# Per-head gate arithmetic ordered by stage across two column halves instead of half by half

### Which function is being tuned?

```python
q, zf, v, g, gate_b, gate_c, xin = jnp.split(x @ w_in, cuts, axis=-1)
zf = zf + b_f
logf = jnp.logaddexp(jnp.log(lb), jnp.log1p(-lb) + jax.nn.log_sigmoid(zf))
k = (1.0 - lb) * jax.nn.sigmoid(-zf)
q = jax.nn.silu(q)
# per chunk and head, b = cumulative sum of logf over the chunk's tokens
b = jnp.cumsum(gc, axis=2)
b_mid = b[:, :, mid:mid + 1]
b_last = b[:, :, -1:]
a = jnp.einsum('bhtk,bhsk->bhts', qc * jnp.exp(b - b_mid), kc * jnp.exp(b_mid - b))
o = (jnp.einsum('bhts,bhsv->bhtv', jnp.where(causal, a, 0.0), vc)
     + jnp.einsum('bhtk,bhkv->bhtv', qc * jnp.exp(b), S))
S = (jnp.exp(b_last[:, :, 0, :, None]) * S
     + jnp.einsum('bhsk,bhsv->bhkv', kc * jnp.exp(b_last - b), vc))
```

### What was edited?

Inside `head_elementwise` each step is done for both halves before the next step begins: two logarithms, two scans, the differences of both halves, two exponentials, two products. The small exponentials into `C1o`, `C2o` and `C2s` move behind the two products. In the query part the two exponentials, the two products, the next two exponentials and the next two products follow each other likewise. Operations, shapes, tiles and tracked dependencies are the same as before.

```diff
--- before.py
+++ after.py
@@ -621,42 +621,47 @@
             def head_elementwise(H, i):
                 h = 4 * H + i
                 T = lambda k, hf: ("t", k, hf)
+                HV = list(enumerate(HALVES))
                 (wv, wres), = ws.acquire(1)
                 banks = fm_block(wv, wres, 0, xnT, "xT", OWN_GROUPS)
                 evac_split(banks, lambda src, c0, c1, pres, hf: ACT(
                     tt[0][:, c0:c1], src, AF.Sigmoid, [pres, "cols"], [T(0, hf)], scale=-1.0, bias=bfneg[:, h:h + 1]))
-                for hf, (a0, a1) in enumerate(HALVES):
+                for hf, (a0, a1) in HV:
                     ACT(tt[1][:, a0:a1], tt[0][:, a0:a1], AF.Ln, [T(0, hf), "cols"], [T(1, hf)], scale=noml[:, h:h + 1], bias=1.0)
+                for hf, (a0, a1) in HV:
                     P.op("dve", lambda e, a0=a0, a1=a1: e.tensor_tensor_scan(
                         out=tt[2][:, a0:a1], data0=mask_own[:, a0:a1], data1=tt[1][:, a0:a1], initial=0.0, op0=ALU.mult, op1=ALU.add),
                         reads=[T(1, hf), "mask_own"], writes=[T(2, hf)])
-                    if hf == 0:
-                        bo = tt[2][:, OC:OC + 512].rearrange("p (c t) -> p c t", t=128)
-                        do = tt[1][:, OC:OC + 512].rearrange("p (c t) -> p c t", t=128)
-                        TT(do, bo, bo[:, :, 64:65].broadcast_to([128, 4, 128]), ALU.subtract, [T(2, hf)], [T(1, hf)])
-                        P.op("dve", lambda e: e.memset(tt[1][:, 0:2], 0.0), reads=[T(2, hf)], writes=[T(1, hf)])
-                        ACT(C2o[:, h, 0:4], bo[:, :, 127], AF.Exp, [T(2, hf)], ["C2o"])
-                        ACT(C1o[:, h, 0:4], do[:, :, 127], AF.Exp, [T(1, hf)], ["C1o"])
-                    else:
-                        bo = tt[2][:, OC + 512:OC + 1024].rearrange("p (c t) -> p c t", t=128)
-                        do = tt[1][:, OC + 512:OC + 1024].rearrange("p (c t) -> p c t", t=128)
-                        bs = smp3(tt[2]); dsm = smp3(tt[1])
-                        TT(do, bo, bo[:, :, 64:65].broadcast_to([128, 4, 128]), ALU.subtract, [T(2, hf)], [T(1, hf)])
-                        TT(dsm, bs, bs[:, :, 3:4].broadcast_to([128, 16, 4]), ALU.subtract, [T(2, hf)], [T(1, hf)])
-                        ACT(C2o[:, h, 4:8], bo[:, :, 127], AF.Exp, [T(2, hf)], ["C2o"])
-                        ACT(C1o[:, h, 4:8], do[:, :, 127], AF.Exp, [T(1, hf)], ["C1o"])
-                        ACT(C2s[:, h, :], bs[:, :, 3], AF.Exp, [T(2, hf)], ["C2s"])
+                bo0 = tt[2][:, OC:OC + 512].rearrange("p (c t) -> p c t", t=128)
+                do0 = tt[1][:, OC:OC + 512].rearrange("p (c t) -> p c t", t=128)
+                bo1 = tt[2][:, OC + 512:OC + 1024].rearrange("p (c t) -> p c t", t=128)
+                do1 = tt[1][:, OC + 512:OC + 1024].rearrange("p (c t) -> p c t", t=128)
+                bs = smp3(tt[2]); dsm = smp3(tt[1])
+                TT(do0, bo0, bo0[:, :, 64:65].broadcast_to([128, 4, 128]), ALU.subtract, [T(2, 0)], [T(1, 0)])
+                P.op("dve", lambda e: e.memset(tt[1][:, 0:2], 0.0), reads=[T(2, 0)], writes=[T(1, 0)])
+                TT(do1, bo1, bo1[:, :, 64:65].broadcast_to([128, 4, 128]), ALU.subtract, [T(2, 1)], [T(1, 1)])
+                TT(dsm, bs, bs[:, :, 3:4].broadcast_to([128, 16, 4]), ALU.subtract, [T(2, 1)], [T(1, 1)])
+                for hf, (a0, a1) in HV:
                     ACT(tt[3][:, a0:a1], tt[1][:, a0:a1], AF.Exp, [T(1, hf)], [T(3, hf)], scale=-1.0)
+                for hf, (a0, a1) in HV:
                     STT(ka[:, i, a0:a1], tt[0][:, a0:a1], oml[:, h:h + 1], tt[3][:, a0:a1], ALU.mult, ALU.mult,
                         [T(0, hf), T(3, hf), "cols"], [("ka", i)])
+                ACT(C2o[:, h, 0:4], bo0[:, :, 127], AF.Exp, [T(2, 0)], ["C2o"])
+                ACT(C1o[:, h, 0:4], do0[:, :, 127], AF.Exp, [T(1, 0)], ["C1o"])
+                ACT(C2o[:, h, 4:8], bo1[:, :, 127], AF.Exp, [T(2, 1)], ["C2o"])
+                ACT(C1o[:, h, 4:8], do1[:, :, 127], AF.Exp, [T(1, 1)], ["C1o"])
+                ACT(C2s[:, h, :], bs[:, :, 3], AF.Exp, [T(2, 1)], ["C2s"])
                 (wv, wres), = ws.acquire(1)
                 banks = fm_block(wv, wres, 0, xnT, "xT", OWN_GROUPS)
                 evac_split(banks, lambda src, c0, c1, pres, hf: ACT(
                     tt[0][:, c0:c1], src, AF.Silu, [pres], [T(0, hf)]))
-                for hf, (a0, a1) in enumerate(HALVES):
+                for hf, (a0, a1) in HV:
                     ACT(tt[3][:, a0:a1], tt[1][:, a0:a1], AF.Exp, [T(1, hf)], [T(3, hf)])
+                for hf, (a0, a1) in HV:
                     TT(qa[:, i, a0:a1], tt[0][:, a0:a1], tt[3][:, a0:a1], ALU.mult, [T(0, hf), T(3, hf)], [("qa", i)])
+                for hf, (a0, a1) in HV:
                     ACT(tt[3][:, a0:a1], tt[2][:, a0:a1], AF.Exp, [T(2, hf)], [T(3, hf)])
+                for hf, (a0, a1) in HV:
                     TT(qb[:, i, a0:a1], tt[0][:, a0:a1], tt[3][:, a0:a1], ALU.mult, [T(0, hf), T(3, hf)], [("qb", i)])
 
             def gla_half(H):
```

### Where does the old version spend its time?

The page is one execution under the profiler, slowest core; times in us unless marked ns, Lnnn a source line. Parts: engine busy times, 40 slices in busy tenths (PEclk is TensorE's granted clock), DMA queues, the critical chain, the costliest instruction groups (busy, mean ns, idle before and its releaser), DMA issues.

```text
span 2556.7 us, 31870 instructions; the slowest of 8 cores (2531.9 to 2556.7 us)
## 1 busy us (share of the span) xinstructions
PE 1917.4 (75%) x11868; PEld 1015.6 (40%) x12037; DVE 980.1 (38%) x1551; ACT 577.1 (23%) x1010; POOL 222.8 (9%) x159
## 2 busy tenths in 40 slices
PE   0465567688787996198347978999999999999933
PEld 0332354354335543087223333343443443443411
DVE  1745424305332162722843434314224224134154
ACT  1766513623355232200520000000000000000021
POOL 0000000001010110000420000000000000000023
PEclk9677789899898998599669999999999999999976
DMA  6333124635654556653055664544444443433311
GB/s 119 104 67 82 26 25 42 66 34 54 108 58 50 58 52 137 198 67 51 1 101 114 107 115 84 91 67 67 66 67 66 67 64 50 72 60 54 50 66 74
DMA packets 286493, 185.23 MB, mean 72 GB/s; under 512 B 85881, under 2 KB 275569, under 8 KB 281267
## 3 DMA queue, kind: packets, MB, share of 16 engines
q0 software_dynamic: 228896, 115.35, 36.0%
q1 hardware_dynamic: 57025, 67.40, 8.6%
q10 hardware_dynamic: 420, 0.43, 0.1%
HBM read 280.55 MB, written 17.97 MB: 117 GB/s over the span
## 4 chain that ended last, share of the span: by engine, by line
PE 59%; DVE 15%; ACT 11%; issue 7%; DMA 6%; DVEq 0%; ACTq 0%; POOLq 0%; POOL 0%; SPq 0%
PE ps L979 15%; PE ps L962 12%; PE ps L965 12%; PE ps L525 8%; ACT arC L274 6%; PE ps L878 5%; PE ps L542 5%; DVE arC L278 4%; DVE stt L443 3%; ACT L274 3%; DVE arA L278 2%; DMA arA<-sh 1%; DMA slots<-w_in 1%; DVE arC L289 1%; ACT arB L274 1%
## 5 line engine op out<-in xcount | busy, mean ns | idle before, releaser
L525 PE MATMUL ps<-arB,slots 128*128 128x512 bf16 (+1 forms) x2256 | 373.4, 324 | 50.3 <-ACT arC L274 29.2
L278 DVE TENSOR_TENSOR arC<-arC,ps 128x512 f32<-128x512 f32 (+1 forms) x416 | 268.8, 647 | 206.4 <-PE ps L979 123.7
L979 PE MATMUL ps<-slots,arA 128*128 128x512 bf16 (+1 forms) x987 | 274.3, 399 | 76.4 <-DVE arC L278 56.1
L274 ACT ACTIVATE misc<-ps 128x512 f32<-128x512 f32 (+1 forms) x152 | 73.8, 486 | 1040.2 <-PE ps L965 1038.4
L278 DVE TENSOR_TENSOR arA<-misc,ps 128x512 bf16<-128x512 f32 x132 | 70.2, 532 | 599.2 <-ACT misc L274 386.0
L525 PEld LDWEIGHTS ps<-arB,slots 128*128 128x128 bf16 x2304 | 178.8, 100 | 241.1 <-issue 70.0
L962 PE MATMUL ps<-arB,slots 128*128 128x512 bf16 (+1 forms) x1225 | 206.7, 320 | 35.4 <-DMA misc<-ln_b 19.4
L965 PE MATMUL ps<-arB,slots 128*128 128x512 bf16 (+1 forms) x1226 | 203.3, 315 | 1.2
L979 PEld LDWEIGHTS ps<-slots,arA 128*128 128x128 bf16 (+1 forms) x1008 | 87.8, 102 | 245.5 <-issue 190.3
L878 PE MATMUL ps<-slots,arA 128*128 128x256 bf16 (+1 forms) x1152 | 130.8, 277 | 60.8 <-DVE arC L278 57.5
L979 PE MATMUL ps<-arA 128*128 128x512 bf16 (+1 forms) x564 | 153.8, 378 | 7.3 <-DVE arA L278 4.9
(11 more groups left out here) (132 smaller groups left out, 1837.5 us busy)
## 6 DMA issues: line engine op xcount, KB each, us to landing
slots<-w_in POOLq DMA_DIRECT2D x40, 512.0 KB, 7.3
slots<-w_in POOLq DMA_DIRECT2D x16, 1024.0 KB, 14.6
arC<-xo SPq DMA_DIRECT2D x16, 1024.0 KB, 14.3
slots<-w_down POOLq DMA_DIRECT2D x14, 1024.0 KB, 12.8
slots<-w_gate POOLq DMA_DIRECT2D x13, 1024.0 KB, 14.0
slots<-w_up POOLq DMA_DIRECT2D x13, 1024.0 KB, 9.8
arA<-w_gate POOLq DMA_DIRECT2D x9, 1024.0 KB, 14.6
arA<-w_up POOLq DMA_DIRECT2D x9, 1024.0 KB, 10.0
```

Source lines behind the costliest of these rows:

```text
L274: P.op("act", lambda e: e.activation(out=out, in_=in_, func=func, bias=bias, scale=scale), reads=reads, writes=writes)
L278: P.op(eng, lambda e: e.tensor_tensor(out=out, in0=in0, in1=in1, op=op), reads=reads, writes=writes)
L525: ins = e.matmul(ps[:, banks[gi], 0:c1 - c0], lhsT=wv[:, k, cb:cb + 128], rhs=xT[:, k, c0:c1], start=(k == 0), stop=(k == KC - 1))
L979: ins = e.matmul(ps[:R, b, :], lhsT=actT[:, kc, c0:c0 + R], rhs=wv[:, kc % 2, 512 * n:512 * (n + 1)], start=(kc == 0), stop=(kc == 3))
```

### How long did it take before?

| | before |
|---|---|
| median of 3 runs | 2557.89 us (2557.58 to 2560.03) |
| the profiled execution | 2558.47 us |
| its span on the slowest core (core 2) | 2556.7 us |
| spans of the eight cores | 2531.9 to 2556.7 us |
| TensorE busy | 1917.4 us, 75% |
| VectorE busy | 980.1 us, 38% |
| ScalarE busy | 577.1 us, 23% |
| granted TensorE clock, core 2 | 0.900 of full speed |

### What did the forecast say?

ScalarE's chain, idle time included, was taken to bound the eight heads: 1.5 (gate) plus 1.6 (query) is 3.1 us a head, 24 to 25 us in all, less about 1 us for late weights, giving 2534.5 us, range 2529 to 2545.

### Did it help?

The kernel now needs 0.98% less time.

| | before | after |
|---|---|---|
| median | 2558.35 us (10 runs) | 2534.11 us (10 runs) |
| ratio after to before | | 0.9902, 95% interval 0.9885 to 0.992 |
| profiled execution, span of its slowest core | 2558.47, 2556.7 us | 2532.59, 2530.7 us |
| TensorE busy on that core | 1917.4 us, 75% | 1937.1 us, 77% |
| ScalarE busy | 577.1 us | 576.4 us |

The kernel became 1.0% faster: 24.2 us by the medians of all ten runs, 25.1 us by the ratio (20.5 to 29.4 us by its interval, of 2558 us). Three of the ten runs after, in which one die had a granted clock of 0.77 to 0.84 instead of 0.90, and two of the ten before (2604 and 2798 us) form a slower state, which the ratio leaves out; the medians of the other runs are 2532.5 and 2557.7 us. ScalarE and VectorE do the same work in the same busy time.

A forecast was written before the change was run, and what follows sets the result against it.

The forecast's parts named there:

- Gate part: Gate arithmetic of each phase 2 head: logarithms back to back, second scan no longer held up, small exponentials end 1.5 us earlier.
- Query part: Query arithmetic of each head: ScalarE's 2.0 us of waits for its scratch tile shrink to about 0.4, 1.6 us gained.
- sum of 3.1 us a head: Gate and query gains together in phase 2: a head goes from 22.2 to about 19.1 us.
- forecast of 24 to 25 us: Gain over all eight heads of phase 2; the value tiles behind each group begin that much earlier.
- TensorE had room: Phase 2 heads: the shortened head, about 19.1 us, still exceeds TensorE's 16.95 us busy.
- 1 us taken off for late weights: Deduction from the heads' gain: about 1 us for weight loads that come late for the shorter head.
- feared loss of clock: Behind the denser heads: mean clock 0.888 instead of 0.900 stretches 1917 us of matmuls by 1.3%, 25 us.
- strongest rival: Lower granted clock, ending at about 2559 us; chances given: within 0.2% 0.04, slower 0.01.

### Why was the prediction right?

- **The main cause.** The gate and query arithmetic is a chain that ScalarE and VectorE pass through in turns, each in program order, and ScalarE's queue, its waits with it, set the pace of this phase. Ordering by stage puts the other half's work into ScalarE's waits. Over the four heads of the second group these waits fell from 27.0 to 15.2 us at nearly the same busy time. A head of the first group fell from 22.16 to 19.02 us, and the two groups together became 12.2 + 12.2 = 24.5 us shorter (88.76 + 89.38 us against 76.54 + 77.15). The kernel took 24.2 us less by the medians, 2534.11 against 2558.35 us, ratio 0.9902 (0.9885 to 0.992). The forecast was 2534.5 us. That it lies within 0.4 us of the measured time is luck: the interval alone is 9 us wide, and two errors in the sum cancel.

- **Gate part: forecast 1.5 us a head, found 1.73 us.** The mechanism was the one named: the second scan no longer waits behind the first half's difference, exponential and product. It began 3.81 us after the first before; now both scans take 2.48 us together. The forecast added durations and gaps of some 0.4 us and was 0.2 us a head too cautious: VectorE's scans, differences and memset took 4.22 us where it had 4.75, and what ScalarE did behind them 1.41 us where it had about 1.1. With only the gate part reordered, and the query part as before, the kernel had ratio 0.9956 (0.9939 to 0.9972) and a gate part of 7.76 us against 9.48.

- **Query part: forecast 1.6 us a head, found 1.42 us.** ScalarE's second exponential of a half overwrites the scratch tile that VectorE's product of that half still reads. Before, that wait of 0.94 us in the first half was about 0.1 us until the product started, its 0.69 us, and 0.15 us until the exponential followed. Now the other half's exponential (about 0.6 us) runs in the meantime, and it is shorter than these three together; the second wait is for the other half's product, which stands behind the first in VectorE's queue. The forecast left 0.4 us of the 2.0 us of waiting; 0.37 + 0.23 = 0.60 us stayed. With only the query part reordered the ratio was 0.9964 (0.9949 to 0.9979). A run that kept the old order but gave the second exponential a scratch tile of its own removed both waits entirely and took 2.24 us a head off, ratio 0.9941 (0.9922 to 0.996). That shows the wait to be one for the tile.

- **The sum of 3.1 us a head held (3.14 us), because the two errors cancel.** The forecast of 24 to 25 us rested on the two terms being independent, and they are: each part alone shortened the head by 1.72 and 1.40 us, together 3.12 us.

- **TensorE had room.** The forecast took ScalarE's chain to stay longer than TensorE's work. Two heads of the second group after the change take 19.30 and 19.37 us and hold 15.3 and 16.4 us of TensorE's busy time, and TensorE's waits for ScalarE in the group fell from 13.7 to 6.9 us and did not vanish. It did not become the bound. The room was small, though: in the first head of that group TensorE was busy for all of its 18.96 us (20.43 of 22.10 us before), and ScalarE's only wait for it stands ahead of that head.

- **The 1 us taken off for late weights was too small for the waits, and its cost at the end is open.** The slowest core after the change has these waits of TensorE for weights:

```profile
PE ps L542 <- DMA slots<-w_in: 11.8, 3, 10.2
PE ps L525 <- DMA slots<-w_in: 2.7, 1, 2.7
```

  The 10.2 us lie ahead of the heads. The other two waits of the first line, 0.7 and 0.9 us, are in the value tiles behind the two groups, where no core of the kernel before waits for weights at all. After the change every core does, 0.5 to 6.7 us and 3.5 us in the mean of the eight. With the gate or the query part alone reordered the same waits are 1.0 and 0.6 us in the mean, and with only the small exponentials moved, where no head is shorter, there are none. So weights do come late behind shorter heads. How much of this reached the end is not shown. In the profiled executions the stretches between and behind the groups took 1.1 and 2.4 us longer in the mean, but the last of them scatters from 1732 to 1756 us over the cores. On core 5 TensorE also waited 5.5 us for weights in the first head, and ScalarE 2.8 us for TensorE; that came before any head had become shorter.

- **Part of the agreement on the slowest cores is chance too.** The spans of the two profiled executions differ by 26.0 us (2556.7 against 2530.7), but on different cores. The first head's sigmoid table load starts at 424.7 us on the slowest core before and at 413.1 us on the slowest after, 11.6 us earlier, and the stretches between and behind the groups then took 1.1 and 9.0 us longer. Over all eight cores this load starts at 419.1 and 418.8 us in the mean, so the part ahead of the change gave nothing; the groups became 24.1 us shorter and the spans 20.8 us. What ties the heads' 24.5 us to the kernel's time is the ratio over many runs, and that three partial changes, which shorten the two groups by 12.8 us (gate part alone), 11.4 us (query part alone) and 17.2 us (own scratch tile), gained 11, 9 and 15 us.

- **The feared loss of clock did not come.** The strongest rival was a lower granted clock behind the denser heads. It would have needed a mean granted clock of 0.888; the slowest core has 0.900 in both. In the last three heads of the second group it is 0.91, 0.91 and 0.94 after the change and 0.85, 0.85 and 0.88 before. In the last 1240 us (1246 before), the SwiGLU part, the rows of busy time are, after and before:

```profile
1290.00:2530.00 1240.00, 1080.33 (x5936) 461.13 (x5936) 432.28 (x639) 87.45 (x161) 104.02 (x73) 0.95 0.44 76
```

```profile
1310.00:2556.00 1246.00, 1069.92 (x5823) 461.52 (x5936) 432.06 (x639) 87.44 (x161) 104.10 (x73) 0.95 0.45 76
```

  The granted clock is the column behind the busy times, 0.95 in both. From its first matmul to the end this part takes 1238.3 us before and 1237.5 us after, in the mean of the cores: what was gained in the heads was not given back there.

- **What could have misled.** The view of waits put 12.1 + 3.7 + 3.1 = 18.9 of ScalarE's 27.0 us of waiting under the tiny exponentials into `C2o` and `C1o`. Moving only these and the one into `C2s`, five in all, behind the products made the kernel 0.16% slower (0.03 to 0.29%): the same waits then stood under the full exponentials, 29.4 us of waiting against 27.9 us in the first group. The tiny operations were the first in the queue to meet the wait, and no cause of it.

- **Activations without a wait, and table loads.** The two logarithms, 0.72 and 0.76 us each, take 1.39 us as a pair, 0.09 us less than their sum. This is not a matter of like operations: before, an exponential of 0.61 us and the logarithm behind it began 0.53 us apart. The Trainium skill, page "ScalarE: Activation LUTs", section "What ACT_TABLE_LOAD costs", says that back-to-back activations overlap by about 93 ns, and the trace agrees. A table load is 1.28 us here and starts within 0.02 us of the end of the activation ahead; the load at 709.96 us is followed by an activation at 711.25 us, so a switch costs 1.29 us in this chain. The same section of the Trainium skill gives a table load as 1283 ns and a drain of about 1380 ns, 2.66 us for a switch. The load agrees with the trace and the drain does not show in ScalarE's timeline, so the measurement decides.

### What carries over to other kernels?

When two in-order engines alternate over a few short steps and the work is already cut in two halves, issue the halves stage by stage, so that one half's step fills the other's wait. The gain is read from the waits of the engine that sets the pace, less the part of each wait that is longer than the step put into it. If those waits are for a reused scratch tile, a second tile can be worth more than the order: 2.24 against 1.42 us a head here. The second tile together with the reordered gate part was not run. Look also at the weights of the blocks behind the part that becomes shorter: they may now come late. A wait listed under a small operation belongs to the chain behind it: ask what the next instruction would wait for if the small one were gone.

### What was not expected of the hardware?

A switch of function table cost ScalarE's chain 1.29 us from the load's start to the next activation's (709.96 to 711.25 us), with no drain visible behind or ahead of it. By the 2.66 us that the Trainium skill, page "ScalarE: Activation LUTs", section "What ACT_TABLE_LOAD costs", gives for a switch, the four of a head would be 10.6 us (an estimate from that page) where the rows have about 5.2 us. Small exponentials that do not wait start 0.10 to 0.12 us apart although each is listed with about 0.2 us; between the two halves, the second and the third of the five, it is 0.19 us. In the order half by half with the five of them at the end, a head grew by only 0.26 us.
